# Stick-breaking scores on all 128 rows of the stacked keys, the keys' first chunk on SP's queue, and a warm-up of 14

## The chip, the cores and the metric

One Trainium2 chip, all 8 of its NeuronCores. The cores don't talk to each other: each computes its own 128 of the 1024 output rows, and recomputes from the inputs whatever it needs of the earlier rows. Five engines work on each core: TensorE (PE; its weight loads are listed as PEld), VectorE (DVE), ScalarE (ACT), GpSimd (POOL) and SyncE (SP), which here only issues DMAs. The metric is device microseconds of the slowest core.

## The reference, cut to what matters

One decoder layer: RMSNorm, one input projection, three groups of heads (mLSTM, stick-breaking attention, attention to 256 memory tokens), gates, an output projection, a second RMSNorm and the residual. The change touches the scores of the stick-breaking group, and the start of the projection that makes its keys:

```python
h = rmsnorm(x, g_pre)
u = h @ w_in                       # q_s, k_s, v_s are columns of u
# stick-breaking, 4 heads of 64, strictly causal, per block of 128 queries
z = jnp.einsum("bthd,bshd->bhts", qb, kb) * scale
sp = jax.nn.softplus(z)
log_beta = z - sp
log_1m = jnp.where(strict, -sp, 0.0)
suffix = lax.cumsum(log_1m, axis=3, reverse=True) - log_1m
a = jnp.where(strict, jnp.exp(log_beta + suffix), 0.0)
out = jnp.einsum("bhts,bshd->bthd", a, vb)
```

## The kernel before

Everything is float32. For TensorE each number is split in two parts of the type fp32r, a rounded high part and a low part (the rest). A product is then three passes: high by high, low by high, high by low. ACT makes the high parts (a copy, line 935) and DVE the low ones (a subtraction, lines 1207 and 1218). Nearly all products go through `product`, whose matmul is line 503; with 8 tiles of the inner dimension, one product of 512 columns is 24 matmuls.

The start. SP issues x in 9 transfers (tile 0 in two halves, tiles 1 to 7 whole) on line 385, and between them, on line 384, four of the five chunks of the keys' weights, each just ahead of the tile of x that it meets. The first chunk (128 KB) is issued by ACT on line 938, behind the parameters (line 937). ACT waits for that first chunk (`keys_high(0)`), then for the parameters, then for each part of x. PE meanwhile runs `WARM_UP` = 17 products of the identity with itself (line 545; each shows as two records), and then takes the key projection tile by tile: for each tile of x the high part (4 matmuls), then the low part (4 more), as ACT and DVE deliver them. DVE waits for the semaphore of the warm-up's end (`warm_ready`) only far later, ahead of the low part of the value weights.

After the keys come the memory tokens' keys and values, the values of the stick-breaking heads (line 503 again; they wait for the row norms, which DVE writes on line 1251 and uses on lines 1262 and 1263), and from then on one order written out by hand on PE, in which small steps of the heads stand between parts of large projections, so that ACT and DVE have time for each answer. Panels of weights are fetched by SP as PE gives their places back (`pj_done`).

The scores of one stick-breaking head are `sb_scores(h)`. `k_stack[:, h, :]` holds the high parts of the head's 64 key rows in one half of the partitions and their low parts in the other (SP moves the low parts there, line 406). `q_hi[:, h, :]` holds the high parts of the queries twice, one copy in each half, so one matmul of 128 rows gives high by high and high by low. `qs_lo` is the rest of the same doubled queries, again in both halves (DVE, one subtraction over all 128 partitions). For each of two banks of 512 keys PE issues a matmul of 128 rows on line 636 and one of 64 rows (`head_part`: rows 0 to 63 or 64 to 127) on line 637; a small bf16 matmul on line 639 adds the causal mask to the last 128 keys and sets `z_done`. Then ACT takes two sigmoids of the 1024 scores, DVE scans and multiplies, PE turns the weights (line 649) and multiplies them with the values (line 657). The order around the four heads:

```python
sb_scores(0); mem_turn(0); key_part(0, 1, 1); key_part(0, 1, 2); key_part(1, 0, 0)
sb_scores(1); mem_turn(1); key_part(1, 0, 1); mem_values(); sb_turn(0, 0)
...
own_queries(0); sb_values(0); sb_scores(2); own_queries(1); sb_turn(1, 0)
...
sb_values(1); sb_scores(3); key_part(1, 1, 2)
```

Of the kernel before, what the change touches and what calls it, by code (L numbers as in the profile page):

```python
# [83 lines left out]
KS_PARTS = [slice(0, 1), slice(1, 2), slice(2, 4), slice(4, 6), slice(6, 8)]  # L84
# [1 line left out]

RESULT_PARTS = [slice(HALF, D), slice(0, PW), slice(PW, HALF)]

WARM_UP = 17
LOW = 2 * KT  # L90

WEIGHTS_STAY = [(0, i, k) for k in range(KT) for i in range(2)] + [(1, 0, k) for k in range(KT)]
# [8 lines left out]
def hybrid_block(nc, x, x_t, gate_in, mem, mem_t, params, w_in, w_ks, w_vs, w_mem, w_out, g_post, out):  # L101
    with ExitStack() as ctx:
        def sem(name):
            return ctx.enter_context(nc.semaphore(name))
# [11 lines left out]
        def place(reg, name, shape, dt=F32):  # L116
            n = size[dt]
            for d in shape[1:]:
                n *= d
            t = nc.alloc_sbuf_tensor_at(name, shape, dt, offset=reg["at"])  # L120
            reg["at"] += -(-n // 64) * 64
            assert reg["at"] <= reg["end"], name
            return t

        def again(reg, skip=0):
            return {"at": reg["base"] + skip, "end": reg["end"]}
# [26 lines left out]
        def home_of(name):  # L153
            return "VS" if name == "v_s" else HOME[name]
# [8 lines left out]
        def w_raw(name):  # L163
            home = home_of(name)
            if home[0] == "H":
                n = int(home[1])
                return x_raw[:, :, PW * n:PW * n + PW]
            return w_raw_of[home][:, :, :]
# [14 lines left out]
        k_s = place(again(r_k, 2 * S * 4), "k_s", [P, 2, S])  # L183
# [66 lines left out]
        qs_lo = place(again(r_sq), "qs_lo", [P, H, P], F32R)  # L250
# [25 lines left out]
        def bank(b, n=HALF, off=0, parts=P):  # L276
            return ps[0:parts, b * HALF + off:b * HALF + off + n]
# [5 lines left out]
        s_ks = [sem(f"s_ks{i}") for i in range(len(KS_PARTS))]  # L283
# [62 lines left out]
        def head_part(t, h):  # L346

            return t[DA * (h % 2):DA * (h % 2) + DA]
# [13 lines left out]
        @block.sync  # L362
        def _(sp):
            x3 = x.rearrange("(t p) d -> p t d", p=P)
            mem3 = mem.rearrange("(t p) d -> p t d", p=P)
            fetched = []

            def panel(name, after=()):
                assert name == PANELS[len(fetched)], name
                before = [n for n in fetched if HOME[n] == HOME[name]]  # L370
                fetched.append(name)
                if before and before[-1] in LAST_USE:
                    sp.wait_ge(pj_done, G[LAST_USE[before[-1]]] + 1)
                src = (w_mem[("mem_k", "mem_v").index(name)] if name in ("mem_k", "mem_v") else w_vs if name == "v_s"
                       else w_out[int(name[3])] if name[:3] == "out" else w_in[IN_PANELS.index(name)])
                sp.dma_start(w_raw(name), src).then_inc(s_raw[HOME[name]], 16)

            fetched.append("k_s")
            for n, (k, tok) in enumerate(X_PARTS):

                for m, ks in enumerate(KS_PARTS):
                    if m and ks.start == k:
                        src = w_ks[k // 2][:, k % 2:k % 2 + ks.stop - k, :]
                        sp.dma_start(w_raw("k_s")[:, ks, :], src).then_inc(s_ks[m], 16)  # L384
                sp.dma_start(x_raw[:, k, tok], x_t[k][:, tok]).then_inc(s_xt[n], 16)  # L385
            panel("mem_k")
            sp.dma_start(m_raw[:, :, :], mem_t).then_inc(s_mt, 16)
            panel("mem_v")
            panel("v_s")
            sp.dma_start(xr_45[:, :, :], x3[:, 4:6, :]).then_inc(s_x[0], 16)  # L390
            sp.dma_start(xr_67[:, :, :], x3[:, 6:8, :]).then_inc(s_x[1], 16)
            sp.dma_start(mraw[:, :, :], mem3).then_inc(s_mem, 16)

            sp.wait_ge(pj_done, G["k_s11"] + 1)
            sp.dma_start(xr_03[:, :, :], x3[:, 0:4, :]).then_inc(s_x[2], 16)
            sp.dma_start(gate_par[:, :], gate_in).then_inc(s_gate, 16)
            panel("k_m0")
            panel("q_c")

            sp.wait_ge(sq_act, 5)  # L400
            sp.wait_ge(sq_dve, 5)
            panel("q_s")

            for h in range(H):
                sp.wait_ge(ks_lowed, h + 1)
                sp.dma_start(head_part(k_stack, h + 1)[:, h, :].bitcast(F32),
                             head_part(ks_low, h)[:, h // 2, :].bitcast(F32)).then_inc(ks_moved[h], 16)

            panel("q_m0")
            panel("v_m0")  # L410
            panel("k_m1")
            panel("q_m1")

            sp.wait_ge(z_done, H)
            panel("z_s")

            sp.wait_ge(av_done, H)
            panel("z_c")
            panel("v_m1")
            panel("o_m0")  # L420
            panel("z_m0")
            panel("z_m1")
            panel("o_m1")

            sp.wait_ge(kv_done, len(ROUNDS))
            sp.wait_ge(n_done, 1)
            sp.dma_start(x_own[:, :], x[PRIOR:S, :]).then_inc(s_end, 16)
            sp.dma_start(gpost[:, :], bass.AP(g_post.tensor, 0, [[0, P], [1, D]])).then_inc(s_end, 16)
            panel("out2")
            panel("out3")  # L430

            sp.wait_ge(pj_done, G["v_m1_1"] + 1)
            panel("out0")
            sp.wait_ge(pj_done, G["v_m1_3"] + 1)
            panel("out1")

            for n, cs in enumerate(RESULT_PARTS):
                sp.wait_ge(res_ready, n + 1)
                sp.dma_start(out[:, cs], result[:, cs]).then_inc(s_result, 16)
            sp.wait_ge(s_result, 16 * len(RESULT_PARTS))  # L440
# [36 lines left out]
        def _(pe):  # L477
# [65 lines left out]
            pe.wait_ge(ident_ready, 1)  # L543
            for _ in range(WARM_UP):
                last = pe.matmul(bank(7, P), ident[:, :], ident[:, :], start=True, stop=True)  # L545
# [79 lines left out]
            def sb_scores(h):  # L625
                if h == 0:
                    pe.wait_ge(p_ready, 1)
                else:
                    pe.wait_ge(k_ready, h)
                    pe.wait_ge(b_ready, h)  # L630
                pe.wait_ge(ks_high, h + 1)
                pe.wait_ge(ks_moved[h], 16)
                k = k_stack[:, h, :]
                for n in range(2):
                    keys = slice(HALF * n, HALF * n + HALF)
                    pe.matmul(bank(4 + n), q_hi[:, h, :], k[:, keys], start=True, stop=False)  # L636
                    pe.matmul(bank(4 + n), head_part(qs_lo, h)[:, h, :], head_part(k, h)[:, keys], start=False,  # L637
                              stop=(n == 0))
                pe.matmul(bank(5, P, HALF - P), identb[:, :], maskb[:, :], start=False, stop=True).then_inc(z_done, 1)

            def sb_turn(h, part):
# [151 lines left out]
            maxima_spread()  # L793
            key_part(0, 1, 0)
            sb_scores(0)
            mem_turn(0)
            key_part(0, 1, 1)
            key_part(0, 1, 2)
            key_part(1, 0, 0)
            sb_scores(1)  # L800
            mem_turn(1)
            key_part(1, 0, 1)
# [4 lines left out]
            own_queries(0)  # L807
            sb_values(0)
            sb_scores(2)
            own_queries(1)  # L810
            sb_turn(1, 0)
# [119 lines left out]
        def _(act):  # L931
# [3 lines left out]
                return act.activation(dst, src, f, **kwargs)  # L935

            act.dma_start(pt[:, :], params).then_inc(s_par, 16)
            act.dma_start(w_raw("k_s")[:, KS_PARTS[0], :], w_ks[0][:, KS_PARTS[0], :]).then_inc(s_ks[0], 16)
            act.preload_act_table_set("natural_log_exp_and_others")
            raised = []  # L940

# [704 lines left out]
```

## Time and profile before

| | us |
|---|---|
| median of 3 runs | 245.14 (244.67 to 245.21) |
| the profiled execution: its own time | 245.16 |
| span of its slowest core (core 6) | 243.4 |
| spans of the other cores | 242.1 to 243.1 |
| busy: PE, PEld, DVE, ACT, POOL | 234.2, 208.1, 152.6, 121.2, 22.9 |

The span runs from a core's first to its last instruction; 1.8 us of the execution's time lie around it. Busy times of PE and PEld overlap, since a weight load can run beside the matmul before it; a matmul's end is modelled, so the distance from start to start says more than a duration. "Ld" rows (PEld) are the loads of the stationary operand.

### The profile page before, as it was taken

How to read it: one execution, taken by the hardware profiler on the slowest of the kernel's cores; microseconds unless marked ns; L12 is line 12 of the kernel's file. 1: busy time of each engine (PE TensorE's matmuls, PEld its weight loads, DVE VectorE, ACT ScalarE, POOL GpSimd, SP SyncE). 2: the span in 40 equal slices, each digit the busy share in tenths (PEclk: the TensorE clock that was granted, in tenths of full speed). 3: DMA queues.
4: the chain of work that ended last, by engine and by line, in shares of the span. 5: the costliest groups of instructions: out<-in, count | busy, mean ns of one | idle time of the engine just before them, and what ended most of it. 6: DMA issues, size and time to landing. Idle time of an engine off the chain costs nothing.

```text
span 243.4 us, 3721 instructions; the slowest of 8 cores (242.1 to 243.4 us)
## 1 busy us (share of the span) xinstructions
PE 234.2 (96%) x1501; PEld 208.1 (85%) x1501; DVE 152.6 (63%) x231; ACT 121.2 (50%) x165; POOL 22.9 (9%) x34
## 2 busy tenths in 40 slices
PE   7999999998999999999999999999999999999990
PEld 7758899998988777988799999888889899998860
DVE  0477739348999639266978497449887993213413
ACT  3566796336573394255362882314437738440321
POOL 4000000000000000000000000000000006995000
PEclk9999999999999999999999999999999999999999
DMA  6999999996015730000196134700293799700002
GB/s 176 291 324 320 325 332 345 323 310 206 0 33 128 221 137 0 3 0 0 24 283 215 48 124 136 211 1 3 58 269 121 209 265 287 176 0 3 0 0 86
DMA packets 9664, 36.48 MB, mean 150 GB/s; under 512 B 1072, under 2 KB 3632, under 8 KB 7088
## 3 DMA queue, kind: packets, MB, share of 16 engines
q1 hardware_dynamic: 9360, 36.09, 48.8%
q10 hardware_dynamic: 288, 0.16, 0.3%
q8 instruction: 12, 0.20, 0.3%
q14 instruction: 4, 0.03, 0.0%
HBM read 34.68 MB, written 0.52 MB: 145 GB/s over the span
## 4 chain that ended last, share of the span: by engine, by line
PE 90%; DMA 5%; DVE 2%; SPq 1%; ACT 1%; issue 1%; DVEq 0%
PE ps L503 66%; DMA x_raw<-in_x_t 5%; PE ps L657 3%; PE ps L753 3%; PE ps L900 2%; PE ps L908 2%; PE ps L668 2%; PE ps L649 1%; PE ps L637 1%; PE ps L672 1%; PE ps L741 1%; PE ps L636 1%; SPq L385 1%; PE ps L701 1%; SPq L384 1%; DVE ht L1207 1%
## 5 line engine op out<-in xcount | busy, mean ns | idle before, releaser
L503 PE MATMUL ps<-ht,w 128*128 128x512 f32 x288 | 71.6, 398 | 0.7 <-ACT ht L935 0.5
L503 PE MATMUL ps<-w,ht 128*128 128x256 f32 (+1 forms) x480 | 71.8, 307 | 0.0
L503 PEld LDWEIGHTS ps<-w,ht 128*128 128x128 f32 x480 | 64.7, 191 | 3.8
L503 PEld LDWEIGHTS ps<-ht,w 128*128 128x128 f32 x288 | 52.3, 188 | 13.5 <-issue 1.9
L935 ACT ACTIVATE w<-w_raw_S 128x2048 fp32r<-128x2048 f32 (+2 forms) x18 | 27.5, 1528 | 15.1 <-DMA w_raw_S<-in_w_in 7.2
L1218 DVE TENSOR_TENSOR w<-w_raw_S,w 128x2048 fp32r<-128x2048 f32 x12 | 27.5, 2291 | 10.5 <-ACT w L935 9.8
L503 PE MATMUL ps<-wvs,ht 128*128 128x264 f32 x192 | 24.1, 286 | 0.8 <-DVEq L1264 0.8
L503 PEld LDWEIGHTS ps<-wvs,ht 128*128 128x128 f32 x192 | 23.6, 188 | 1.0 <-DVEq L1264 1.0
L935 ACT ACTIVATE sb_room<-ps 128x1024 f32<-128x1024 f32 (+1 forms) x16 | 12.6, 812 | 22.5 <-PE ps L649 16.2
L472 POOL TENSOR_TENSOR w<-w_raw_S,w 128x512 fp32r<-128x512 f32 x4 | 5.0, 1291 | 198.9 <-ACT w L935 198.9
L1207 DVE SCALAR_TENSOR_TENSOR ht<-x_raw,pt,ht 128x1024 fp32r<-128x1024 f32 (+1 forms) x9 | 10.4, 1164 | 12.4 <-ACT ht L935 12.4
L1444 DVE TENSOR_TENSOR kw<-ps,cols 128x512 f32<-128x512 f32 (+1 forms) x8 | 5.0, 624 | 14.9 <-PE ps L741 14.9
L1371 DVE SCALAR_TENSOR_TENSOR k_m<-k_m,pt 128x1023 f32<-128x1023 f32 (+2 forms) x9 | 11.5, 1282 | 1.5 <-ACT k_m L935 1.3
L935 ACT ACTIVATE ht<-x_raw,pt 128x1024 fp32r<-128x1024 f32 (+1 forms) x9 | 9.4, 1054 | 5.5 <-DMA x_raw<-in_x_t 5.2
L1386 DVE TENSOR_TENSOR_SCAN sb_room<-sb_room 128x1024 f32<-128x1024 f32 x4 | 9.2, 2290 | 4.7 <-ACT sb_room L935 4.7
L935 ACT ACTIVATE v_m<-ps,rsx 128x256 f32<-128x256 f32 x16 | 7.5, 470 | 7.0 <-PE ps L503 6.7
L1392 DVE TENSOR_TENSOR sb_room<-sb_room,sb_room 128x1023 f32<-128x1023 f32 x4 | 4.9, 1225 | 8.3 <-ACT sb_room L935 8.2
L472 POOL TENSOR_TENSOR ht<-x_raw,ht 128x512 fp32r<-128x512 f32 x8 | 10.0, 1299 | 0.0
L1200 DVE SCALAR_TENSOR_TENSOR ps<-xr 128x1024 f32<-128x1024 f32 x4 | 4.9, 1229 | 6.6 <-DMA xr<-in_x 6.3
L545 PE MATMUL ps<-ident 128*128 128x128 f32 x34 | 6.6, 381 | 1.6 <-POOL ident L447 1.6
L935 ACT ACTIVATE ps<-xr 128x1024 f32<-128x1024 f32 x4 | 4.1, 1029 | 7.7 <-DMA xr<-in_x 7.2
L935 ACT ACTIVATE w<-w_raw_K 128x2048 fp32r<-128x2048 f32 x3 | 5.8, 1918 | 4.3 <-DMA w_raw_K<-in_w_in 3.8
(226 smaller groups left out, 311.6 us busy)
## 6 DMA issues: line engine op xcount, KB each, us to landing
w_raw_S<-in_w_in SPq DMA_DIRECT2D x10, 1024.0 KB, 7.1
x_raw<-in_x_t SPq DMA_DIRECT2D x7, 512.0 KB, 11.0
w_raw_S<-in_w_mem_kv SPq DMA_DIRECT2D x2, 1024.0 KB, 19.2
xr<-in_x SPq DMA_DIRECT2D x2, 1024.0 KB, 27.9
xr<-in_x SPq DMA_DIRECT2D x1, 2048.0 KB, 19.7
w_raw_K<-in_w_in SPq DMA_DIRECT2D x2, 1024.0 KB, 9.5
w_raw_T<-in_w_in SPq DMA_DIRECT2D x2, 1024.0 KB, 7.6
x_raw<-in_w_out SPq DMA_DIRECT2D x2, 1024.0 KB, 7.7
```

The source lines that it names most:

```text
L472: ins = pool.tensor_tensor(lo[:, ks, :], raw[:, ks, :], hi[:, ks, :].bitcast(F32), ALU.subtract)
L503: last = pe.matmul(dst, stat(i, k), move(j, k), start=(n == 0), stop=(n == 3 * KT - 1))
L545: last = pe.matmul(bank(7, P), ident[:, :], ident[:, :], start=True, stop=True)
L657: last = pe.matmul(bank(7, DA, DA * h), share_of(h)[:, P * t:P * t + P], v_s[:, t, DA * h:DA * h + DA], start=(t == 0), stop=(t == NT - 1))
L753: last = pe.matmul(bank(5, VW, VW * i), kw[:, r % 2, 2 * j + i, :], v_m[p][:, t, i, :], start=(t == 0 and i == 0), stop=(t == OWN - 1 and ...
L935: return act.activation(dst, src, f, **kwargs)
L1200: chain(dve.scalar_tensor_tensor(out=ps[:, 6 * HALF:8 * HALF], in0=src, scalar=1.0, in1=src, op0=ALU.mult, op1=ALU.mult, accum_out=ssx[:, ...
L1207: dve.scalar_tensor_tensor(out=ht[:, 1, k, tok], in0=x_raw[:, k, tok], scalar=pt[:, PT_GPRE + k:PT_GPRE + k + 1], in1=ht[:, 0, k, tok].bit ...
L1218: dve.tensor_tensor(w_part(name, 1), w_raw(name), w_part(name, 0).bitcast(F32), ALU.subtract).then_inc(w_lo, 1)
L1371: ins = dve.scalar_tensor_tensor(out=o, in0=src[:, max(first - back, 0):width - back], scalar=w, in1=o, op0=ALU.mult, op1=ALU.add)
L1386: chain(dve.tensor_tensor_scan(keep[:, S - 1::-1], keep[:, S - 1::-1], keep[:, S - 1::-1], 1.0, ALU.mult, ALU.bypass))
L1444: dve.tensor_tensor(kw[:, r % 2, 0:2 * m, :].rearrange("p (t h) e -> p t h e", h=2), bank(4, 2 * m * P).rearrange("p (t h e) -> p t h e", ...
```

## The change

Three edits. The second matmul of each bank takes all 128 rows of `qs_lo` and of the stacked keys, which adds the product of the two low parts. SP issues the first chunk of the keys' weights as its first transfer, ahead of the first half of x's tile 0, and ACT no longer issues it. The warm-up has 14 products.

```diff
-WARM_UP = 17
+WARM_UP = 14
@@ sync
             for n, (k, tok) in enumerate(X_PARTS):
                 for m, ks in enumerate(KS_PARTS):
-                    if m and ks.start == k:
+                    if ks.start == k and tok.start == 0:
                         src = w_ks[k // 2][:, k % 2:k % 2 + ks.stop - k, :]
                         sp.dma_start(w_raw("k_s")[:, ks, :], src).then_inc(s_ks[m], 16)
                 sp.dma_start(x_raw[:, k, tok], x_t[k][:, tok]).then_inc(s_xt[n], 16)
@@ sb_scores
                     pe.matmul(bank(4 + n), q_hi[:, h, :], k[:, keys], start=True, stop=False)
-                    pe.matmul(bank(4 + n), head_part(qs_lo, h)[:, h, :], head_part(k, h)[:, keys], start=False,
-                              stop=(n == 0))
+                    pe.matmul(bank(4 + n), qs_lo[:, h, :], k[:, keys], start=False, stop=(n == 0))
@@ scalar
             act.dma_start(pt[:, :], params).then_inc(s_par, 16)
-            act.dma_start(w_raw("k_s")[:, KS_PARTS[0], :], w_ks[0][:, KS_PARTS[0], :]).then_inc(s_ks[0], 16)
             act.preload_act_table_set("natural_log_exp_and_others")
```

## Rows read from the trace of the kernel before

**Rows 1.** The page: the chain that ended last, shares of the span by engine.
```profile
PE 90%; DMA 5%; DVE 2%; SPq 1%; ACT 1%; issue 1%; DVEq 0%
```

**Rows 2.** The chain of core 6 up to 60 us: start, length, what.
```profile
4.70 10.99 DMA x_raw<-in_x_t
...
15.72 1.16 ACT ht L935
...
16.91 1.30 DVE ht L1207
...
18.25 37.23 PE ps L503 x252
...
55.72 0.40 DVE v_s L1263
```

**Rows 3.** The chain of core 6 around the first head's scores, and a long stretch after.
```profile
86.55 0.24 PE ps L636
86.79 0.43 PE ps L637
87.22 0.43 PE ps L636
87.65 0.42 PE ps L637
88.07 0.16 PE ps L639
...
88.68 5.46 PE ps L503 x24
```

**Rows 4.** Weight loads by line and shape: busy, mean ns, idle before them.
```profile
L503 PEld LDWEIGHTS ps<-ht,w 128*128 128x128 f32 x288 | 52.3, 188 | 13.5 <-issue 1.9 <-DVE ht L1207 1.5
...
L637 PEld LDWEIGHTS ps<-k_stack,qs_lo 64*128 64x128 f32 x8 | 1.5, 183 | 2.2 <-issue 2.2
...
L639 PEld LDWEIGHTS ps<-maskb,identb 128*128 128x128 bf16 x4 | 0.4, 96 | 1.0 <-issue 1.0
```

**Rows 5.** The chain of core 6: the memory scores, 64 rows by 256 columns.
```profile
79.96 1.13 PE ps L681 x8
```

**Rows 6.** DVE on core 6: the last head's shares, and the wait before them.
```profile
125.05 1.23 DVE L1392 TENSOR_TENSOR sb_room<-sb_room,sb_room 128x1023 f32<-128x1023 f32 x1 [1.52 <-ACT sb_room L935]
```

**Rows 7.** SP's first issues on core 5.
```profile
0.81 0.85 SPq L385 DMA_DIRECT2D x_raw<-in_x_t  x2
```

**Rows 8.** Core 5 around its first product: start, length, instruction, idle before it.
```profile
8.04 0.42 ACT L935 ACTIVATE w<-w_raw_S 128x256 fp32r<-128x256 f32 x1 [5.03 <-DMA w_raw_S<-in_w_ks]
...
9.21 1.72 PE L503 MATMUL ps<-ht,w 128*128 128x512 f32 x6 [1.38 <-ACT ht L935]
```

**Rows 9.** The same of core 6, with its warm-up.
```profile
1.59 6.55 PE L545 MATMUL ps<-ident 128*128 128x128 f32 x34 [1.59 <-POOL ident L447]
7.90 4.61 PE L503 MATMUL ps<-ht,w 128*128 128x512 f32 x16
...
8.78 1.15 ACT L935 ACTIVATE ht<-x_raw,pt 128x1024 fp32r<-128x1024 f32 x1 [1.30 <-DMA x_raw<-in_x_t]
```

**Rows 10.** DMA issues of core 5's first 20 us: KB each, us to landing.
```profile
x_raw<-in_x_t SPq DMA_DIRECT2D x2, 256.0 KB, 6.4
w_raw_S<-in_w_ks ACTq DMA_DIRECT2D x1, 128.0 KB, 6.8
w_raw_S<-in_w_ks SPq DMA_DIRECT2D x1, 128.0 KB, 6.7
```

**Rows 11.** Core 6 by stretches: length, busy (count) of PE, PEld, DVE, ACT, POOL; granted clock, DMA, GB/s.
```profile
8.00:20.00 12.00, 11.27 (x46) 7.60 (x45) 7.19 (x8) 7.32 (x8) 0.00 (x0) 1.00 1.01 319
...
237.40:242.40 5.00, 0.00 (x0) 0.00 (x0) 2.35 (x5) 1.13 (x4) 0.00 (x0) 1.00 0.36 105
```

**Rows 12.** Warm-up alone (line 545), cores 1 and 5: length, PE, PEld, clock, DMA, GB/s.
```profile
2.00:7.00 5.00, 5.00 (x25) 5.00 (x25) 1.00 0.87 222
...
6.50:7.50 1.00, 1.00 (x11) 1.00 (x11) 1.00 1.00 324
```

## The prediction

> **What bounds the kernel now.** I read the page's shares first, then the chain of waits in order of time, then single lines.
>
> The chain is 90% PE [rows 1]: DMA has 5%, all other engines and queues some 5%. Read in order of time [rows 2], it has two parts on the slowest core. Up to 18.25 us the end is set by data: x's tile 4, issued at 4.70, lands 10.99 us later, ACT makes its high part (15.72), DVE its low part (16.91), and PE runs from 18.25 without a gap: 252 matmuls in 37.23 us. After that PE is the bound, but for one short stop at 55.72, where it waits for DVE's first use of the row norms. So a microsecond taken out of PE's own sequence behind 18.25 comes off the end, and one taken out before it comes off only if the landing of x moves.
>
> The first head's scores lie well behind that point [rows 3]. The reader is to see that three of the four large matmuls there take 0.43 us each, though each has 512 columns like those of line 503, of which 24 take 5.46 us, 0.2275 each. The weight loads say why [rows 4]: PEld sits idle before the loads of line 637 (2.2 us before 8, 0.28 each) and of the mask's line 639 (1.0 before 4, 0.25), so those loads start only when the matmul before them is through, while line 503's 288 loads, just as long (188 ns), have 0.05 us of idle time each. 183 ns of load in line and some 215 to 228 of columns are about the 0.43 seen. It is not the 64 rows alone: the second matmul of line 636 has all 128 rows and also takes 0.43, behind one of 64. And the memory scores, 64 rows by 256 columns, eight in a row without a 128-row matmul between them, take 1.13 us [rows 5], 0.14 each, less than their own loads could take in line. What costs is the change between 128 and 64 rows, in either direction.
>
> **The change part by part.**
>
> *All 128 rows.* No matmul is added or removed, the columns stay 512; each head has four changes of row count before (128 to 64, back, to 64, and to the mask's 128) and none after. The nearest rows of what comes instead are line 503's: full rows, a new stationary operand for every matmul, 0.2275 us [rows 3, 4]. Per head the three slow steps are 0.43 + 0.43 + 0.42 = 1.28 and become 3 x 0.2275 = 0.68: 0.60 saved. The mask's step is 0.16; its load of 96 ns now goes under the matmul before it: 0.10 saved, with 0 (the bf16 load stays in line) and 0.16 (the whole step hides) as bounds. Together 0.70 per head; the other three heads repeat the pattern (line 637 has 8 such loads, line 639 has 4), so 4 x 0.70 = 2.8 us. Bounds: 0 if the loads stay in line for another reason, 4 x 0.76 = 3.0 above. A loss by the added rows themselves is excluded by line 636, which already reads all of `k_stack` in 0.24 us when it is the first of a head.
>
> [...]
>
> Does something else end these stages once PE is 0.7 us sooner per head? The scores also reach ACT 0.7 us sooner, since `z_done` moves with them, and the panels that SP fetches are released by PE's own progress; so the chains between two heads move as a whole. The tightest place is DVE's in front of the last head, where long convolution steps stand: it waits 1.52 us there for ACT before the last shares [rows 6]. Three heads before it have moved by 2.1 and the last by 0.7 more, so 0.8 us of that wait remain. Nothing new is late.
>
> *First chunk on SP.* One DMA moves from ACT's queue to the head of SP's. Each of SP's x transfers is issued one issue later, 0.85 / 2 = 0.43 us [rows 7]; so are the weight panels behind them. ACT loses one issue and waits for the data anyway (idle 5.03 us before its first copy on core 5 [rows 8]). The waiting instruction is the same; behind it stand ACT's high parts of x, DVE's low parts and PE's first product. On core 6 the first product starts when the warm-up ends, at 7.90, but on core 5 only at 9.21, behind the first chunk, at 8.04 [rows 8, 9]. There SP's own chunk of the same size took 6.7 us, ACT's 6.8 and x's first halves 6.4 [rows 10], so the first product may come some 0.4 us sooner, not more. I cost this at nothing for the end: between 8 and 20 us the DMA engines are busy all the time (share 1.01 [rows 11]), and the bytes ahead of tiles 1 to 7 are the same in either order. The cover is the wait for tile 1 (ACT idle 1.30 [rows 9]) and for the later tiles. If landings followed the issues, it would cost 0.43.
>
> *Warm-up of 14.* Six records fewer. A record takes about 0.2 us at first (25 in 5.00) and 0.1 later (11 in 1.00) [rows 12]: 0.6 us off at the pace at which the warm-up ends. [...] On core 6 the first product comes 0.6 us sooner [rows 9] and PE then waits 0.6 longer for tile 1: nothing at 18.25. The other side is the clock: 28 records at the slow pace still reach to 1.59 + 28 x 0.21 = 7.5, and core 1, slow until 7.0, had its step inside that. A gap of up to 2 us behind it is harmless by the one long gap here: after the last matmul the granted clock stays 1.00 for 5.0 us [rows 11]. If that cover is gone, the first 8 matmuls take 0.43 instead of 0.23, 1.6 us at most, less what the wait for tile 1 hides.
>
> *Sum.* The profiled execution took 245.16, its span 243.4, with 1.8 around it; the median of the runs shown is 245.14, the same. 245.16 - 2.8 + 0 = 242.4. Bounds of the parts: 0 to -3.0 for the scores, +0.4 to -0.6 for the start.
>
> **The rivals.**
>
> *The start's gain goes through.* If PE's early work counted, the 0.6 us would come off as well: 241.8. For it: core 6's first product follows the warm-up at once. Against: tile 4's wait on the chain, and the stop for the row norms, a second place where an early PE waits.
>
> *x comes later by its issue.* +0.43: 242.8. For it: every x issue does move. Against: tile 4 lands 11 us after its issue, it queues behind bytes, not issues.
>
> [...]
>
> *The clock is late* on some core: up to 1.6 back, 244.0.
>
> *Slower: the first chunk blocks the queue.* On ACT's queue the chunk let x pass; at the head of SP's all of x stands behind it. Its price is what it needs beyond its bytes: on core 5 it took 6.8 us for half the bytes of x's halves (6.4) [rows 10]. If half of that, 3.4, were added to each tile of x, PE's unbroken run would begin 3.4 later: 245.16 - 2.8 + 3.4 = 245.8. It decides from a delay of 2.8. Against: the next chunk, in SP's queue between parts of x, took 6.7, as long as what stands around it.
>
> **How the numbers follow.** Forecast 0.71, start's gain 0.12, x later 0.07, loads in line 0.04, late clock 0.03, blocked queue 0.03. The likeliest's own range is 242.1 to 242.8; the first three hold 0.90, and with the spread of the start's landings between executions (the cores' spans differ by 1.3) the range is 241.5 to 243.3. A measurement of this kernel tells about 0.2%, 0.5 us, from no change: faster is all but loads in line and blocked queue, less a little for a late clock: 0.92; same 0.05; slower 0.03.
>
> **What would show it.** Right: lines 636 and 637 step at 0.22 to 0.24 us, the idle time of PEld before lines 637 and 639 is gone, each head's scores take 0.7 us less, the chain behind them is PE as before, and the first product is earlier while PE's unbroken run starts no earlier relative to x's landings. Wrong: steps of 0.4 remain on all rows; or a new stop of PE between 88 and 140 us takes the gain back; or x's tiles land over 0.5 us later; or PE's first products run at half pace past 9 us.

## The result, and the profile after

The changed kernel takes 242.99 us in the median, beside 244.97 for the kernel before on the same chip: a ratio of 0.9928 (95% interval 0.9908 to 0.9947), 1.8 us less (1.3 to 2.3). Forecast were 242.4 and 2.7 less. The time lies in the range, the size is two thirds of what was forecast, and the experiments below say which of the edits takes the rest back. Executions in which a whole die ran at a lower clock are left out of this and of every comparison below.

The profiled execution took 244.71, the highest of the nine that are compared. Its page: the span, the shares of the chain, and TensorE's granted clock in 40 slices of 6.1 us.

```profile
span 243.0 us, 3709 instructions; the slowest of 8 cores (240.2 to 243.0 us)
...
PEclk9988999999999999999999999999999999999999
...
PE 91%; DMA 4%; DVE 1%; SPq 1%; ACT 1%; issue 0%; DVEq 0%
```

Seven cores have spans of 240.2 to 241.0, the slowest, core 7, 243.0. The two eights in the clock's row are new.

The chain of core 7 around the first head's scores, the counterpart of [rows 3]:

```profile
89.31 0.24 PE ps L636
89.55 0.23 PE ps L637
89.78 0.23 PE ps L636
90.01 0.23 PE ps L637
90.25 0.07 PE ps L638
```

1.00 us where there were 1.68: every large matmul is at 0.23, and the mask (now line 638) at 0.07. The weight loads by line (busy, mean ns, idle before them), beside [rows 4]:

```profile
L637 PEld LDWEIGHTS ps<-k_stack,qs_lo 128*128 128x128 f32 x8 | 1.5, 190 | 0.3
L636 PEld LDWEIGHTS ps<-k_stack,q_hi 128*128 128x128 f32 x8 | 1.5, 189 | 0.3
L638 PEld LDWEIGHTS ps<-maskb,identb 128*128 128x128 bf16 x4 | 0.4, 95 | 1.1 <-issue 1.1
```

Line 637's idle time is gone (2.2 to 0.3 us for 8). The mask's is not (1.1 for 4), and yet its step is 0.07: there the load, 0.10 us long, comes late (90.08) and still ends before the matmul ahead of it does (90.18 against a modelled 90.25). Idle time before a load is a hint; the distance in the chain is the price.

The start is another matter. The chain of core 7 up to 60 us, beside [rows 2]:

```profile
3.60 10.90 DMA x_raw<-in_x_t
...
14.53 1.16 ACT ht L934
...
15.71 1.29 DVE ht L1205
...
17.05 43.01 PE ps L503 x274
```

It is x's tile 2 that comes last here; ACT takes it up at 14.53, on the mean of the eight cores at 12.9 instead of 12.2 before. And PE's 274 matmuls take 43.01 us, 0.157 each against 0.148 in [rows 2]. PE on that core (start, length, instruction, idle before it), and the same by stretches (length; busy time and count of PE, PEld, DVE, ACT, POOL; granted clock; DMA share; GB/s):

```profile
7.16 2.10 PE L503 MATMUL ps<-ht,w 128*128 128x512 f32 x8
10.90 2.43 PE L503 MATMUL ps<-ht,w 128*128 128x512 f32 x8 [1.64 <-ACT ht L934]
15.82 9.41 PE L503 MATMUL ps<-ht,w 128*128 128x512 f32 x32 [2.50 <-ACT ht L934]
```

```profile
13.40:15.80 2.40, 0.00 (x0) 0.01 (x1) 0.09 (x1) 1.18 (x2) 0.00 (x0) 1.00 0.91 294
17.00:20.30 3.30, 3.25 (x8) 2.58 (x9) 3.23 (x4) 2.63 (x3) 0.00 (x0) 0.50 1.04 348
20.40:24.00 3.60, 3.60 (x18) 2.95 (x17) 2.62 (x3) 2.58 (x4) 0.00 (x0) 1.00 1.03 347
```

PE stands for 2.50 us in front of tile 2, starts again, and 1.1 us later the granted clock falls to 0.50. Eight matmuls take 3.3 us there; 18 take 3.6 after it. Some 7 matmuls that would have fitted in are lost, 7 x 0.22 = 1.5 us. Core 7 starts the keys' last matmul at 35.72, the others at 32.6 to 33.3. The rest of its lag, about 1 us, is put down to the late tile 2. Core 3 shows such a fall too, from 11.67 to 15.08, behind a stop of 2.79:

```profile
11.14 3.30 PE L503 MATMUL ps<-ht,w 128*128 128x512 f32 x8 [2.79 <-ACT ht L934]
```

These eight take 3.30 instead of 2.42, but the fall is over before PE's unbroken run begins, and core 3 loses about 0.4 of a microsecond only. The profile of before has no fall after the warm-up on any core. Other executions of that kernel are not free of something like it: in 7 of the 57 whose cores are on record, the slowest core is 1.2 to 2.8 us behind the middle one, and in six of these that core's mean granted clock is 0.980 to 0.987, where most cores have 0.99 and more. In the change it is 5 of 15, by 1.3 to 2.4 us.

DVE's wait ahead of the last head's shares, of which 0.8 us should be left, is 0.82 or 0.83 on every core (1.52 on every core before):

```profile
125.14 1.22 DVE L1390 TENSOR_TENSOR sb_room<-sb_room,sb_room 128x1023 f32<-128x1023 f32 x1 [0.82 <-ACT sb_room L934]
```

### The profile page after: what moved, and what is told of

It is laid out like the page before. It is cut to its first block, busy times and chain, and to the rows that moved or that the text cites. A ratio compares the mean times of both kernels' runs of the same rounds, so it can differ in the third digit from the quotient of the medians.

```text
span 243.0 us, 3709 instructions; the slowest of 8 cores (240.2 to 243.0 us)
## 1 busy us (share of the span) xinstructions
PE 231.5 (95%) x1495; PEld 208.5 (86%) x1495; DVE 152.5 (63%) x231; ACT 122.0 (50%) x165; POOL 22.9 (9%) x34
## 4 chain that ended last, share of the span: by engine, by line
PE 91%; DMA 4%; DVE 1%; SPq 1%; ACT 1%; issue 0%; DVEq 0%
PE ps L503 69%; DMA x_raw<-in_x_t 4%; PE ps L656 3%; PE ps L752 3%; PE ps L899 2%; PE ps L907 2%; PE ps L667 2%; PE ps L648 1%; PE ps L671 1%; PE ps L740 1%; PE ps L636 1%; PE ps L637 1%; PE ps L700 1%; DVE ht L1205 1%; SPq L385 1%; SPq L384 1%
## 5 line engine op out<-in xcount | busy, mean ns | idle before, releaser
L503 PE MATMUL ps<-ht,w 128*128 128x512 f32 x288 | 72.8, 404 | 4.3 <-ACT ht L934 4.1
L503 PEld LDWEIGHTS ps<-ht,w 128*128 128x128 f32 x288 | 53.6, 192 | 16.9 <-issue 5.3
L656 PE MATMUL ps<-v_s,sb_room 128*128 128x64 f32 x64 | 7.6, 272 | 0.0
L656 PEld LDWEIGHTS ps<-v_s,sb_room 128*128 128x128 f32 x64 | 7.5, 192 | 0.1
L752 PE MATMUL ps<-v_m,kw 128*128 128x129 f32 x56 | 7.6, 274 | 0.0
## 6 DMA issues: line engine op xcount, KB each, us to landing
x_raw<-in_x_t SPq DMA_DIRECT2D x7, 512.0 KB, 12.1
xr<-in_x SPq DMA_DIRECT2D x1, 2048.0 KB, 15.4
```

The lines of the kernel that those rows point to most:

```text
L503: last = pe.matmul(dst, stat(i, k), move(j, k), start=(n == 0), stop=(n == 3 * KT - 1))
L656: last = pe.matmul(bank(7, DA, DA * h), share_of(h)[:, P * t:P * t + P], v_s[:, t, DA * h:DA * h + DA], start=(t == 0), stop=(t == NT - 1))
L752: last = pe.matmul(bank(5, VW, VW * i), kw[:, r % 2, 2 * j + i, :], v_m[p][:, t, i, :], start=(t == 0 and i == 0), stop=(t == OWN - 1 and ...
```

## The experiments

The change has three edits: R, all 128 rows; S, the first chunk at the head of SP's queue; W, the warm-up of 14. The kernels below ran beside the kernel before (medians 244.78, 244.97, 245.04 and 245.12 on the chips concerned).

| what | median us | ratio to before, 95% |
|---|---|---|
| S alone | 245.05 | 1.0017 (0.9994 to 1.0040) |
| R alone | 242.18 | 0.9886 (0.9867 to 0.9905) |
| R + W | 242.26 | 0.9889 (0.9866 to 0.9913) |
| R + S | 242.71 | 0.9916 (0.9892 to 0.9939) |
| R + S + W, the change | 242.99 | 0.9928 (0.9908 to 0.9947) |
| the change once more | 242.95 | 0.9921 (0.9890 to 0.9951) |
| R, chunk behind tile 0 on SP | 242.19 | 0.9866 (0.9838 to 0.9894) |
| R + W, chunk behind tile 0 on SP | 242.44 | 0.9880 (0.9842 to 0.9919) |

**R alone.** The kernel before with only this:

```
-    pe.matmul(bank(4 + n), head_part(qs_lo, h)[:, h, :], head_part(k, h)[:, keys], start=False,
-              stop=(n == 0))
+    pe.matmul(bank(4 + n), qs_lo[:, h, :], k[:, keys], start=False, stop=(n == 0))
```

> Only the 128-row edit; warm-up 17 and the first chunk on ACT's queue as before. Theory (the rows give all of the gain, the two edits of the start give a part back): lines 636 and 637 step at 0.23 us, the mask's at 0.07, 0.7 us less per head, 2.8 in all, about 242.1 to 242.3 beside a kernel before of 245.0; that is faster than the whole change (242.99, ratio 0.9928). Rival (the start's edits cost nothing and the rows give only 2.0, the rest taken back by a wait behind the heads): 243.0, and a new stop of PE between 88 and 140 us.

242.18 us, 2.8 less by the ratio and 2.6 by the medians. So the rows carry the whole gain, as large as the prediction's term, and the other two edits together cost 0.8 us.

**S alone.** The kernel before with ACT's issue of the chunk gone and SP's first transfer in its place:

> Only the first chunk on SP's queue, ahead of x; 64 rows and warm-up 17 as before. Theory A (one queue moves fewer bytes in the first 5 us than two): 0.5 us slower, 245.5, fewer bytes landed by 5 us than before (490 against 625 KB on the mean of the cores). Theory B: no change, 245.0.

245.05: no difference that can be told, though the interval (0.1 us less to 1.0 more) also holds the 0.5 us forecast by theory A, and the bytes landed early do fall, as that theory said (below). PE's first key product starts 0.6 us sooner on the mean of the cores (8.36 to 7.76), and nothing of that arrives. Cores 3 and 4 show a fall of the clock.

**R + S and R + W.**

> The 128-row edit and the first chunk at the head of SP's queue; warm-up stays at 17. Theory A (SP's order delays x): x's tile 2 taken up at 12.9 on the mean of the cores, not 12.2, the keys' last matmul some 0.5 us later, 242.8. Theory B (warm-up): as the rows alone, 242.2, no fall of the clock in the first 25 us.

> The 128-row edit and the warm-up of 14; the first chunk stays on ACT's queue. Theory A (SP's order is what delays x): as the rows alone, 242.2, x's tile 2 taken up by ACT at 12.2 on the mean of the cores as before. Theory B (the shorter warm-up lets the clock fall: PE works earlier, then stands longer before tiles 1 and 2): 0.5 to 1 us above the rows alone, and in the profile a core whose granted clock is 0.5 for a stretch between 10 and 21 us.

S on top of R costs 0.5 us in the medians, though the intervals of the two overlap; W on top of R costs 0.1, which can't be told from nothing. The sum is a little less than the whole loss of 0.8. Where S costs, the slowest core shows it. R + S on core 4, PE first (idle before it in brackets), then stretches:

```profile
10.36 2.42 PE L503 MATMUL ps<-ht,w 128*128 128x512 f32 x8 [0.89 <-ACT ht L934]
15.57 9.66 PE L503 MATMUL ps<-ht,w 128*128 128x512 f32 x29 [2.80 <-ACT ht L934]
```

```profile
15.60:21.60 6.00, 6.00 (x14) 4.73 (x15) 5.94 (x6) 4.41 (x5) 0.00 (x0) 0.50 1.00 331
21.60:27.00 5.40, 5.40 (x25) 4.43 (x24) 3.77 (x5) 2.98 (x3) 0.00 (x0) 1.00 0.99 334
```

The same story as core 7's in the change, twice as long: a stop of 2.80 in front of tile 2, then 14 matmuls in 6.00 us at the halved clock. Some 13 are missing, 2.9 us, and this core's span is 243.7 where the R-alone kernel has 239.7 to 240.6. R + W has a fall as well, on core 7 after a stop of 2.49, but between 8.76 and 12.17:

```profile
8.80:12.10 3.30, 2.85 (x7) 2.33 (x8) 2.37 (x3) 2.94 (x5) 0.00 (x0) 0.50 1.05 348
12.30:16.00 3.70, 3.70 (x18) 3.04 (x17) 2.48 (x4) 2.82 (x3) 0.00 (x0) 1.00 0.93 305
```

Core 7's last key matmul starts there at 32.28, as on the others: PE would have waited for x anyway. What a fall costs depends on when it comes.

**Is it one queue instead of two, or the chunk's place?** The bytes that the chip's cores have received by 5 us differ between the kernels with S and those without: 625 KB a core before, 621 with R, 603 with R + W; but 415 with S, 390 with R + S, 490 and 418 in the change's two profiles. That is the first thing that the prediction had excluded. Either x and the keys go slower since all of it is in one queue, or since the chunk is first. So R with the chunk on SP as well, but behind both halves of tile 0:

```
+    if n == 1:
+        sp.dma_start(w_raw("k_s")[:, KS_PARTS[0], :], w_ks[0][:, KS_PARTS[0], :]).then_inc(s_ks[0], 16)
```

> The 128-row edit, warm-up 17, and the first chunk on SP's queue but behind both halves of x's tile 0. Theory (one queue instead of two moves fewer bytes in the first 5 us): 400 to 490 KB landed by 5 us on the mean of the cores, as with the chunk at the head, where before, the rows alone and the rows with a warm-up of 14 show 600 to 625. Rival (it is the head: all eight cores first ask for the same 128 KB): 600 KB and more by 5 us. Time 242.3 to 242.8; with the chunk taken up later, PE stands less before tile 1, so fewer falls of the clock than with the chunk at the head.

And R with the chunk left on ACT and the second half of tile 0 moved there, so that two queues share the head:

> The 128-row edit, warm-up 17, the first chunk on ACT's queue as before, and the second half of x's tile 0 behind it on ACT's queue too, so that the second queue carries 416 KB instead of 160. Theory (two queues side by side move more at first): 620 KB or more by 5 us, and the time as the rows alone, 242.2, since later tiles set PE's unbroken run. Rival (the second queue only takes what the first loses): the same bytes, but tile 0's second half taken up later than 7.9 us on the mean, 242.2 to 242.6.

The first: 242.19, as R alone and a little under the range expected, and 658 KB by 5 us. One queue does it as well as two, if x stands first. Stretch 2 to 5 us of this kernel, cores 0 and 4 (the lowest of the eight), and then of the change, cores 1 and 7 (its lowest and highest):

```profile
2.00:5.00 3.00, 3.00 (x16) 3.00 (x16) 0.00 (x0) 0.52 (x1) 1.70 (x8) 1.00 0.79 221
2.00:5.00 3.00, 3.00 (x16) 3.00 (x16) 0.00 (x0) 0.52 (x1) 1.71 (x9) 1.00 0.72 205
```

```profile
2.00:5.00 3.00, 3.00 (x16) 3.00 (x16) 0.00 (x0) 0.94 (x2) 1.70 (x9) 1.00 0.58 92
2.00:5.00 3.00, 3.00 (x16) 3.00 (x16) 0.00 (x0) 1.67 (x3) 1.70 (x9) 1.00 0.86 259
```

The last number is GB/s. In the two kernels with the chunk behind tile 0 every core moves 205 to 249; with the chunk first, in five profiles, 2 to 4 of the eight cores move only 75 to 96, a different set each time. (Before, and with R or R + W, where the chunk is on ACT's queue, it is 159 to 266.) The second kernel was worse, 243.31, in two groups of executions (243.0 to 243.3, and 244.7 to 244.8, where one core's mean granted clock is 0.979), and missed both expectations: 468 KB by 5 us, and tile 0's second half was taken up at 9.90 instead of 7.93. It does not separate the theories, since it has the keys' second chunk second in SP's queue.

What is shown is that the chunk at the head costs bytes in the first microseconds, and that one queue alone does not. Why is open. It is not the chunk itself that comes slowly. Core 1 of the change, one of the slow ones, in two stretches:

```profile
2.00:3.00 1.00, 1.00 (x6) 1.00 (x6) 0.00 (x0) 0.53 (x1) 0.85 (x6) 1.00 0.57 167
3.00:4.50 1.50, 1.50 (x9) 1.50 (x8) 0.00 (x0) 0.42 (x1) 0.85 (x4) 1.00 0.50 14
```

By 3 us the core has received 159 KB, as much as the chunk's 128 and the parameters' 32; in the 1.5 us after that, in which x should follow, it moves 14 GB/s. The 17 slow cores of the five profiles all show it: 154 to 171 GB/s from 2 to 3 us, 14 to 49 from 3.0 to 4.5. So x stands behind the chunk. The theory that all eight cores first ask for the same 128 KB does not say why the pause comes after these bytes, and no run here tells that theory from another cause.

By 12 us most of the gap is made up: 2427 to 2516 KB a core in four profiles with the chunk first, 2542 to 2584 before, with R and with R and the chunk behind tile 0. At the 319 GB/s of [rows 11] the difference would be 0.1 to 0.5 us, an estimate. And the cores that pause are not, as a rule, those that end last. The slowest cores of the four profiles (core 7 in both of the change, 4 with R + S, 3 with S) had 762, 220, 546 and 616 KB by 5 us, three of them more than the mean. Why tile 2 lands late on just these cores no run shows.

The whole change with the chunk behind tile 0 instead:

> The whole change, 128 rows and warm-up 14, with one difference: SP issues the first chunk behind both halves of x's tile 0 instead of ahead of them. Theory (the chunk at the head of all eight cores' queues is what costs: 390 to 490 KB by 5 us instead of 600 to 660, later tiles, more standing, falls of the clock): 242.2, as the rows alone, and 600 KB or more by 5 us. Rival (the shorter warm-up costs it together with the move to SP): 242.8 to 243.0 as the whole change.

242.44, 0.5 under the change repeated on the same chip, with 669 KB by 5 us. It rests on three executions, and the intervals overlap. Its clock fell on cores 2 and 6 (from 12.0 to 15.4, behind stops of 1.92 and 1.94), early enough: the last key matmuls start there at 32.60 and 32.80.

**The change once more.**

> The whole change once more, on the same chip as the next two. 243.0, 0.5 to 0.8 above the rows alone (242.18), and its slowest core up to 2.5 us above its middle core in some executions, where the rows alone show 0.2 to 0.9.

242.95, with 242.99 the first time. The loss against R alone, 0.8 us, is real: all 15 executions of the change take 242.66 or more, all 11 of R alone and of R with the chunk behind tile 0 take 242.53 or less. The intervals say it less sharply: R alone ends at 0.9905, the change begins at 0.9908 the first time and at 0.9890 the second. Core 7 fell again in this profile, from 17.38 to 20.79 behind a stop of 2.33, and was the slowest (242.7). On the mean of the executions the slowest core of the change is 1.0 to 1.3 us behind the middle one; with R alone 0.5. The middle core itself is 0.2 to 0.5 later (240.5 and 240.2, R alone 240.0). So a part of the loss is on every core, and the larger part is the slowest core's own, which in the four profiles with S is each time one whose clock fell.

**Fill PE's stops.** If the fall is what costs, products into an unused bank behind key tiles 0 to 2 should keep the clock up:

```
+FILL = 5
 ...
+    if k < 3:
+        for _ in range(FILL):
+            pe.matmul(bank(7, P), ident[:, :], ident[:, :], start=True, stop=True)
```

in the change, and, as a control for what the fillers cost, in R alone.

> The whole change, and 5 products of the identity after each of the keys' tiles 0, 1 and 2, so that PE stands less while x lands. Theory (what the two edits of the start give back is mostly the clock: PE works off tile 0 sooner, stands longer before tiles 1 and 2, and on some core the granted clock falls to half for 3.4 us or 6.8 us): no fall before 25 us on any core, time 242.3 to 242.5, 0.5 below the whole change. Rival (x lands later because one queue moves fewer bytes at first, and that alone delays the end): the fillers change nothing, 243.0, or cost up to 0.5 more.

> Control: the 128-row edit alone (first chunk on ACT's queue, warm-up 17) with the same 15 fillers. 15 products are 30 records at 0.11 us, 3.3 us of PE work, that fit into the waits for x as far as there are any (1.5 us idle on the mean of the cores between 6 and 20 us). Theory: up to 0.5 slower than the rows alone, 242.2 to 242.7, no fall of the clock. If the fillers are not hidden at all: 3.3 us slower, 245.5.

243.11 and 243.63. No fall in the filled change's profile, PE's idle time between 6 and 20 us 0.69 us instead of 2.66, and yet no gain: 0.1 slower than the change. (Two other of its executions, at 245.6, have a core 2.7 and 3.2 us behind the middle one, so the profile does not speak for all.) The control is 1.45 slower than R alone (1.2 by the ratios), so the fillers have a price of their own where x is in time, and its profile has a fall on core 5 all the same:

```profile
10.15 3.45 PE L504 MATMUL ps<-ht,w 128*128 128x512 f32 x8 [1.87 <-ACT ht L938]
```

The expectation was missed in both; as a test of the cure this is inconclusive, since price and gain can't be parted.

**A warm-up of 8**, with R: longer stops, and x where it was.

> The 128-row edit, first chunk on ACT's queue, and a warm-up of 8: 16 records at 0.21 us end at 5.0 us, before most cores' step to the full clock (4.6 to 7.8 us in the runs so far), and PE then stands 2 to 4 us until its first product. Theory (the warm-up must reach to the first product, or the clock is late or falls): several cores at half clock for a stretch inside 8 to 20 us; 0.4 to 2 us above the rows alone, 242.6 to 244.2. Rival (the stage waits for x anyway): 242.2.

242.70, in the range of the theory. The stops ahead of the first product grow to 1.6 to 4.2 us and PE idles 2.61 us between 6 and 20 us, as long as in the change. Three cores show a fall (1 and 3 from 8 to 15, behind 4.0 us; 5 for 3.4 us), and cores 1 and 3 start the keys' last matmul at 33.5, about 1 us after those of R alone. Core 4 shows none, with the longest stop of all. Its stop and what follows:

```profile
5.40:9.50 4.10, 0.00 (x0) 0.01 (x1) 0.01 (x1) 1.15 (x3) 0.00 (x0) 1.00 1.02 315
9.60:13.00 3.40, 3.40 (x8) 2.74 (x9) 2.59 (x3) 3.00 (x5) 0.00 (x0) 1.00 1.02 321
13.00:17.00 4.00, 4.00 (x19) 3.25 (x18) 3.17 (x3) 2.29 (x4) 0.00 (x0) 1.00 0.88 292
```

The clock's column reads 1.00 in all three, and yet eight matmuls take 3.40 us from 9.60 on, 0.43 each, as in the stretches that read 0.50, and 19 take 4.00 after it. In [rows 12] it reads 1.00 too, both beside 25 records in 5.00 us and beside 11 in 1.00. So at the start a 1.00 does not tell the pace, and how many matmuls a stretch holds is the better sign. All five cores without a fall step at 0.43 us from their second key matmul on, up to 10.1 us (cores 2 and 7) or 12.9 to 13.1 (6, 0 and 4); then they step at 0.23. This kernel was meant to lengthen the stops, and it shortened the warm-up so far that its records take 0.21 us each to its end (but for the last, 0.11 and 0.16 on cores 1 and 3), the pace at which [rows 12] begin; what it says of stops is little.

**What a change of rows costs.** The kernel before, with the order of each head's matmuls altered, so that the two of 128 rows come first and then the two of 64:

```
                     pe.matmul(bank(4 + n), q_hi[:, h, :], k[:, keys], start=True, stop=False)
+                for n in range(2):
+                    keys = slice(HALF * n, HALF * n + HALF)
                     pe.matmul(bank(4 + n), head_part(qs_lo, h)[:, h, :], head_part(k, h)[:, keys], start=False,
                               stop=(n == 0))
```

> The kernel before with one thing changed: the two 128-row matmuls of a head stand together, then the two 64-row ones, so the row count changes twice per head instead of four times (128 to 64, and 64 to the mask's 128). Theory (a change of row count costs the load in line, in either direction): two steps per head stay at 0.43, line 637's first and, if the mask's load is the one in line, 0.16 for the mask; two go to 0.23: 4 x 2 x 0.20 = 1.6 us saved, 243.3 beside a kernel before of 244.9. [...]

243.57, 1.55 less than the kernel before beside it. Its chain, one head's scores, and the loads of the two matmuls of 64 rows (now line 639):

```profile
86.55 0.47 PE ps L636 x2
87.01 0.66 PE ps L639 x2
87.67 0.16 PE ps L641
...
86.94 0.29 PEld L639 LDWEIGHTS ps<-k_stack,qs_lo 64*128 64x128 f32 x2 [0.37 <-issue]
```

1.29 us where [rows 3] have 1.68. The two of 128 rows take 0.47, so each is at its 0.23; the first of 64 takes 0.43 and the second, again 64 rows, the 0.23 that is left of 0.66. The first of the two loads comes after 0.37 us of idle time, the second with none, though it is for the same 64 rows. Two of four changes of row count are gone per head, eight in all: 1.55 / 8 = 0.19 us each, beside the 0.20 by which a step falls. R takes away all 16, and 2.6 to 2.8 / 16 is 0.16 to 0.18, the mask's change being cheaper than the rest.

## Why the prediction was right, and where not

*The rows: right.* The steps are 0.24, 0.23, 0.23, 0.23 and 0.07, forecast 4 x 0.23 and 0.06. 0.68 per head, 2.7 for four; the kernel with R alone gained 2.6 to 2.8, the forecast was 2.8. The cause given, the change between 128 and 64 rows and not the 64 rows, is shown by the regrouped kernel. No run shows loads in line on equal rows, the case of 245.2 (0.04 in the chances): PEld is idle 0.3 us in all before line 637's 8 loads on the same 128 rows, and its matmuls step at 0.23. A change of rows costs 0.20 us here; no run shows by what mechanism. The prediction's 215 ns for 512 columns have no row: the runs show 0.43 a matmul at the granted 0.50, half of which is 0.21, an estimate, and 0.23 in the scores.

*Nothing new is late behind the scores: right.* The chain is PE throughout between 88 and 140 us, on all eight cores, and DVE's wait is 0.82 where 0.8 were forecast.

*The sign for the mask was wrong* though its step came out: PEld's idle time before its load stayed.

*The start at nothing: this step failed, by 0.8 us,* twice its own bound of +0.4. Two of the signs of being wrong came as well: tile 2 is taken up 0.7 us later, and on cores 3 and 7 products run at half pace past 9 us. That 242.99 still lies in the range is owed to the range's width, drawn for the spread of the start's landings, and so in part to luck; it lies outside the 242.1 to 242.8 of the likeliest case. The step had two covers. The first was that the bytes ahead of tiles 1 to 7 are the same in either order. Their number is, their pace is not: 390 to 490 KB by 5 us instead of 600 to 660, and ACT takes up tile 2, on the mean of the cores, at 12.4 to 12.9 instead of 12.1 in three of the four profiles with S. How the one leads to the other on the core that ends last stays open. The rival "x comes later by its issue", 242.8, came nearest in size, but by another mechanism; issues as such cost nothing, since the kernel with the chunk on SP behind tile 0 delays all of x from tile 1 by one issue too and runs at 242.19. "The first chunk blocks the queue" had the right place and too high a price, 3.4 where S costs 0.5.

The second cover was that a stop of PE is harmless, by the granted clock of 1.00 for 5.0 us after the last matmul [rows 11]. That row held only for where it stands. At the start the clock fell behind shorter stops, in the kernels with S from 0.8 us before PE went on (14.81 for 15.57, R + S) to 1.8 after it (17.38 for 15.54, the change repeated). The rival of the late clock was priced at up to 1.6 and given 0.03; its mechanism happened in most profiles of kernels with S or W, on one or two of the eight cores in each, and cost up to 2.9 on one core. That the time is the slowest core's makes such an event likelier than it looks from one core.

*The first product is earlier, and nothing comes of it: right.* 8.36 to 7.39 on the mean of the cores.

So R alone, or R with the chunk behind tile 0 on SP, is the better kernel: 242.2, 0.8 under the change.

## What to carry to other kernels

Neighbouring matmuls of 512 columns with 128 and 64 rows cost some 0.2 us at each change here; filling up to 128 rows (2.6 to 2.8 us), or grouping by row count (1.55), took that away without a matmul less. An earlier first product (8.36 to 7.39) was worth nothing while later tiles of x set the end, and PE's stops were longer with it (1.36 us between 6 and 20 us on the mean of the cores before, 2.66 in the change), behind which the granted clock of core 7 fell to 0.50 for 3.4 us in the stretch where PE is the bound. Before costing a reordered transfer at nothing, look on every core at the bytes that have landed after the first microseconds, and at when each tile is taken up: the first did not tell which core would be last.

## What the runs showed of the hardware

The granted clock fell to 0.50 15 times before 25 us in the profiles, 12 times for 3.4 us and three times for 6.8, each behind stops of PE of 1.5 to 4.0 us in one piece or two. Stops as long went by without a fall too: 3.24, 2.78 and 2.47 us on cores 0, 5 and 2 with R + W, where the matmuls that follow keep the full pace (12 in 3.20 us on core 0). So the length of the stop does not decide alone. By the core's span, beside the median of the run's cores without a fall, the three falls that reached past 20 us, into PE's unbroken run, went with 2.1 to 3.6 us, the late tile ahead of them included. Nine that were over by 17.8 us went with 0.7 us or less. The other three don't fit a rule by time alone: 2.2 and 2.3 us in the kernel with tile 0's second half on ACT's queue (over by 15.7), 3.1 in the filled control (over by 13.96). No profile of the kernel before, of R alone or of R with the chunk behind tile 0 has one.

With the keys' first 128 KB at the head of every core's SP queue, 2 to 4 of the eight cores moved 75 to 96 GB/s from 2 to 5 us, and hardly anything from 3.0 to 4.5 (14 to 49); with x at the head and the chunk behind it, all moved 205 to 249.
